# A ring of eleven weight buffers instead of ten, with small tiles joined to make room

### What does this kernel compute?

```python
z = rms_norm(x) @ w_in            # q, k, v, conv value/gate, branch gates a and b
q, k = rms_norm(q), rms_norm(k)   # per head, 3 groups x 4 heads of 64
A = combine_groups([window_attn(q[g], k[g], v[g], WIN[g], DIL[g]) for g in range(3)])
c = causal_dwconv(ua * sigmoid(ub), conv_w) + conv_b                      # width 31
B = silu(layer_norm(c)) @ w_conv_out
x = x + (sigmoid(ga) * (A @ w_att) + sigmoid(gb) * B) @ w_out
g, up = split(rms_norm(x) @ w_gate_up)                                    # 2816 each
y = x + (silu(g) * up) @ w_down
```

### What does the change do?

The ring gets an eleventh buffer of 4 KB per partition. Eight small tiles become slices of three larger ones: `eps`, `ssum` and `quarters` of `small`; `xpsum` and `xproot` of `roots`; the two `zb` and two `za` of `zab`. Every tile is rounded up to 32 bytes per partition, so the joined ones take less. Each chunk from number 10 on is issued when the chunk eleven places earlier has been used. The place of mask, kcT and vc in the queue, `GA0 + NRAW - 1`, moves from behind `XP0 + 1` to behind `XP0 + 2`.

```diff
-NRAW, NW = 10, 3
+NRAW, NW = 11, 3
...
-    eps = perm("eps", [P, 2])
+    small = perm("small", [P, 6 + DS * NH])
+    eps = small[:, 4:6]
...
-    xpsum = perm("xpsum", [P, NXP])
-    xproot = perm("xproot", [P, NXP])
+    roots = perm("roots", [P, 2 * NXP])
+    xpsum, xproot = roots[:, 0:NXP], roots[:, NXP:]
...
-    zb = [perm(f"zb{i}", [P, NGLU]) for i in range(2)]
-    za = [perm(f"za{i}", [P, NGLU]) for i in range(2)]
+    zab = perm("zab", [P, 4, NGLU])
+    zb, za = ([zab[:, 2 * n + i, :] for i in range(2)] for n in range(2))
...
-    ssum = perm("ssum", [P, 4])
-    quarters = perm("quarters", [P, DS * NH])
+    ssum, quarters = small[:, 0:4], small[:, 6:]
```

### What did one profiled run look like?

One profiled execution on the slowest core, in us unless ns is written; L12 is line 12 of the kernel. 1 busy time (PEld: TensorE's weight loads), 2 busy tenths in 40 slices (PEclk: granted clock), 3 DMA queues, 4 the chain that ended last, 5 costly groups with the idle time before them and its releaser, 6 DMA issues.

```text
span 359.9 us, 7749 instructions; the slowest of 8 cores (354.2 to 359.9 us)
## 1 busy us (share of the span) xinstructions
PE 349.2 (97%) x3132; PEld 337.1 (94%) x3132; DVE 191.7 (53%) x555; ACT 115.5 (32%) x236; POOL 7.5 (2%) x13
## 2 busy tenths in 40 slices
PE   8999999999999999999959999999999999999997
PEld 8899999999999999977849899999999999999997
DVE  1337789998999999989682215432222222210000
ACT  2424477544644323537743730130000000000000
POOL 0000020000000000000210000000000000000000
PEclk9999999999999999999998999999999999999999
DMA  7999999589979593299987178888888988889940
GB/s 191 308 334 342 344 335 321 177 270 322 320 156 222 136 240 125 79 310 316 249 254 216 66 245 292 249 288 280 308 295 287 300 290 301 256 258 308 296 143 15
DMA packets 24603, 90.38 MB, mean 251 GB/s; under 512 B 2852, under 2 KB 4388, under 8 KB 24168
## 3 DMA queue, kind: packets, MB, share of 16 engines
q1 hardware_dynamic: 24424, 89.41, 79.8%
q10 hardware_dynamic: 144, 0.48, 0.6%
HBM read 88.27 MB, written 7.08 MB: 265 GB/s over the span
## 4 chain that ended last, share of the span: by engine, by line
PE 67%; DVE 20%; DVEq 6%; issue 3%; DMA 2%; ACT 1%; ACTq 0%; SPq 0%
PE ps L561 58%; DVE conv L1043 11%; DVEq L1038 4%; DMA xg<-xg 2%; DVE wlo L975 2%; DVE xs L995 2%; PE ps L574 2%; PE ps L620 1%; DVE xsq L981 1%; DVE xlo L1005 1%; DVE kT L1033 1%; PE ps L585 1%; ACT xhi L788 1%; PE ps L656 1%; PE ps L668 1%
## 5 line engine op out<-in xcount | busy, mean ns | idle before, releaser
L561 PE MATMUL ps<-nx,raw 128*128 128x132 f32 x704 | 79.5, 276 | 0.0
L561 PEld LDWEIGHTS ps<-nx,raw 128*128 128x128 f32 x704 | 79.4, 190 | 0.0
L1043 DVE SCALAR_TENSOR_TENSOR conv<-ubuf,vx,conv 128x128 f32<-128x128 f32 x240 | 71.8, 347 | 4.7
L561 PEld LDWEIGHTS ps<-xn,raw 128*128 128x128 f32 x384 | 45.5, 193 | 2.2 <-issue 1.7
L561 PE MATMUL ps<-xn,raw 128*128 128x132 f32 x384 | 46.5, 280 | 0.0
L561 PE MATMUL ps<-ax,raw 128*128 128x132 f32 x352 | 39.8, 276 | 0.0
L561 PEld LDWEIGHTS ps<-ax,raw 128*128 128x128 f32 x352 | 39.7, 190 | 0.0
L561 PE MATMUL ps<-xw,raw 128*128 128x162 f32 x256 | 36.5, 302 | 0.4 <-DVE xw L1165 0.3
L561 PEld LDWEIGHTS ps<-xw,raw 128*128 128x128 f32 x256 | 35.6, 189 | 1.1 <-issue 0.5
L533 PE MATMUL ps<-xhi,whi 128*128 128x344 f32 (+3 forms) x96 | 32.0, 333 | 0.0
L535 PE MATMUL ps<-xhi,wlo 128*128 128x344 f32 (+3 forms) x96 | 30.3, 316 | 0.0
(11 more groups left out here) (183 smaller groups left out, 454.1 us busy)
## 6 DMA issues: line engine op xcount, KB each, us to landing
raw<-weights SPq DMA_DIRECT2D x128, 512.0 KB, 5.8
raw<-xp SPq DMA_DIRECT2D x8, 512.0 KB, 8.5
kvs<-cache SPq DMA_DIRECT2D x7, 584.0 KB, 17.9
xs<-x SPq DMA_DIRECT2D x4, 896.0 KB, 13.1
raw<-weights SPq DMA_DIRECT2D x8, 384.0 KB, 4.8
kcT<-kcT SPq DMA_DIRECT2D x1, 1152.0 KB, 8.6
vc<-vc SPq DMA_DIRECT2D x1, 1152.0 KB, 12.0
kvs<-cache SPq DMA_DIRECT2D x1, 1016.0 KB, 18.9
```

The lines of the kernel that those rows point to most:

```text
L561: mm = T.matmul(bank(u), raw[n % NRAW][:, o:o + P], x[:, k, :], start=k == 0, stop=k == nk - 1)
L1043: V.scalar_tensor_tensor(dst, src, w, dst, ALU.mult, ALU.add)
```

### What were the times without the change?

| | before |
|---|---|
| time, median of 3 | 359.18 us |
| profiled execution: time, span of its slowest core | 361.7 us, 359.9 us |
| span of the eight cores | 354.2 to 359.9 us |
| TensorE matmul busy | 349.2 us (97%) |
| VectorE, ScalarE busy | 191.7 us (53%), 115.5 us (32%) |
| DMA | 90.38 MB, mean 251 GB/s |
| idle ahead of the second transposition of probabilities (L656), cores 4, 5, 7 | 0.9, 1.4, 2.2 us |

### What did the forecast say?

TensorE was taken to bound the kernel, busy 349.2 of 359.9 us, the slowest core setting the time. Both waits gone: up to 4.5 us less; only the first: 1 to 2; 2 taken off 359.18 gave 357.2 us, range 354.8 to 359.8.

### Did it help?

Change in run time: +0.41%.

The change made the kernel slower: the median of its undisturbed runs is 360.81 us (360.27 to 361.08) against 359.18 us, a ratio of 1.0041 with a 95% interval of 1.0022 to 1.0061. Runs in which a whole die was slow, or that took over 1.5% more than the fastest of their kernel, are left out of every comparison here, and the rest are called undisturbed.

A forecast was written before the change was run, and what follows sets the result against it.

The forecast's parts named there:

- the wait for xp chunks: ScalarE on core 7, before the row squares: a 0.92 us wait, covered by the change, probably with its 1.6 us clock step.
- the few cores that stand between 165 and 195 us: Slowest core sets the time: cores 4 and 7 span 359.9 and 358.2 us where core 5 takes 354.7.
- The 0.92 us: ScalarE on core 7 at the second transposition of the probabilities, read as waiting for an xp chunk to land.
- 2 us off the time: Whole kernel: 2 us taken off 359.18 us, giving 357.2 us; faster was given 0.58.
- core 4's 3.3 us stand without a releaser: Xp units on core 4: 3.30 us, then 1.7 us of clock loss; given an even chance to go.
- only the first wait gone: Core 7's wait and clock step go but core 4's gap stays: 1 to 2 us less.
- The strongest way to the other side: Shifted transfers put an unexplained 3.3 us gap with its clock step on a late core: 361.5 us; slower given 0.14.
- the joined tiles: Small tiles: forecast to change only addresses; the rival had them cost in VectorE or ScalarE, ratio 1.003 to 1.005, no chance given.
- the late block alone sets both kernels: Xp units, either kernel: released transfers make TensorE's program blocks late; holding them in the kernel before gives ratio 0.98 to 0.99.

### Why was the prediction wrong?

The main cause: the change does free TensorE from the wait for xp chunks (the eight chunks of x rows that stand in for the third group's values, 32 short matmuls each), and TensorE then runs through these xp units on some cores faster than its own program arrives. A 16 KB block of instructions comes late behind the weight transfers, TensorE stands 3 to 4 us, its clock halves for a moment (1.7 us more, on some cores 3.4), and the slowest core ends as late as before or later. With the transfers that the xp units release held back until the last xp unit had ended, the changed kernel took 358.2 us, 0.986 (0.980 to 0.993) of the kernel before on the same chip; without the hold it is 1.003 to 1.004 of it on two other chips.

- That the time is set by the few cores that stand between 165 and 195 us and then lose clock: right. In the profiled execution with the change seven cores span 353.3 to 355.3 us and core 7 359.0.
- That the wait for xp chunks would go: right, but the wait was read from the wrong row. The 0.92 us was a drain in ScalarE's own program, about 1.2 us long in both kernels; ScalarE's wait for the chunk was 3.05 us on that core and 1.7 to 3.3 us on all eight, and the chunk it waited for was the third, which the change moves ahead of the 2.3 MB of cached keys and values. It is gone on seven cores and 0.8 us on one. TensorE's stand before the second transposition fell from 0.9 to 2.5 us to 0.6 us on all eight. It takes both halves: with the eleventh slot alone seven of eight cores kept a stand of 2.4 to 3.1 us there or at the first xp unit, and with the mask and the cached keys and values moved alone five kept 1.5 to 2.2 us.
- That this would take 2 us off the time: wrong; +1.6 us was measured. The step that failed is the even chance that core 4's 3.3 us stand without a releaser would go, as if it had nothing to do with the change. It is a wait for program: TensorE had run out of instructions. With the change it stands again, 3.0 us on core 7 of one chip and 2.8 to 3.9 us on four cores of another, and every such stand ended 1.3 to 1.6 us after a 16 KB packet on the instruction queue had ended.
- How much of it the change brings: of the cores of profiled executions there stood 2 us or more between matmuls at this block 5 of 16 with the change, 3 of 16 with the old order and ring of ten, 2 of 8 with the new order and ring of ten, none of 8 with the old order and ring of eleven, none of 24 where the traffic was held back (in either ring) or thinned. The 5 against 3 are few. That the change itself makes it worse rests more on the times, 1.0041 (1.0022 to 1.0061) on one chip and 1.0032 (1.0000 to 1.0064) on another, and on the clock: on the second chip 25 of 88 cores with the change had a mean clock of 0.991 or less, which is about twice the usual loss, against 6 of 128 before.
- That with only the first wait gone 1 to 2 us would be saved: this does not follow from the rows that were read. In them core 4 is the slowest at 359.9 us, and its stand before the transposition was 0.9 us, of which 0.6 us stay in any case; it would have kept nearly all of its span. Nor did the gain reach the middle of the cores: the median core of the two profiled executions went from 355.35 to 354.4 us, but over 11 executions with the change and 16 before on the second chip it is 357.9 against 357.6 us.
- Why the late block shows once the xp wait is gone is argued, not shown: the wait was also time in which the program caught up. In the xp units 127 matmuls go by in about 4.8 us (from 180.6 to 185.4 us on core 7, a short wait among them), where in the projections 32 take 3.8 us and so 127 some 15, and all the while the chunks keep the DMA engines 90% busy. For it speaks that with the transfers held back 6 of 8 cores of the ring of eleven stood at the block border before this one, and none of 8 with the ring of ten. Against it, two cores of the old order with the ring of ten stood 3.0 and 2.1 us for ScalarE and then 3.0 and 2.5 us for the late block all the same.
- The strongest way to the other side was named: an unexplained gap with its clock step on a late core, 361.5 us. That is nearly what came, but it was held for an accident, and given 14%. A stand that the trace could not explain, of the size of the whole forecast, deserved a question before it got a chance.

The rule in the Trainium skill's page "Runtime: NRT & Kernel Launch", section "Instruction fetch mechanics", is that a sequencer refills its instructions in 16 KiB blocks of 256, over a DMA queue of its own and while it executes the block before. The trace agrees: 25 packets of 16 KB, one per 127 or so matmuls with their weight loads. The same section calls the cost of a block border mostly hidden. Here it is hidden on 36 of 48 cores with full traffic; on the other twelve TensorE stood 0.9 to 4.1 us at this border.

The rivals: the joined tiles are not seen to cost anything (ring of ten with them: 0.9994, 0.996 to 1.0029, stands as before). That the late block alone sets both kernels is refuted: the kernel before with the same hold stayed at 1.0015 (0.9978 to 1.0051), with no late block at this border, because TensorE's stand at the transposition (2.0 to 3.4 us on seven of eight cores) was still there. Only both cures together bring the time down: with the ring of eleven and the new order, holding the transfers back gave 0.986 and thinning them 0.987 (0.982 to 0.992).

What stays open: what makes the first block late, on some cores and not on others of the same program and also where the transfers were held back, and why the block after a late one comes nearly 3 us later even with no traffic. Also how much of the 1.6 us comes from each half of the change: the slot alone measured 1.0008 (0.9966 to 1.005), and the new order alone has only two undisturbed runs.

### What carries over to other kernels?

A wait that goes away sends its engine into the next stretch earlier, and the next limit may be one that the wait had hidden; look at what that stretch needs per microsecond, the program included. Short matmuls use up instructions fast, and where they coincide with a burst of large transfers it can pay to hold the burst until they are over. When a program is timed by its slowest core, read the core that is late and not the median one, over more than one execution, take a wait from a row that names its releaser, and explain its stands before giving them odds.

### What was not expected of the hardware?

The delay of a program block has two parts that add. From the start of a block (its first matmul) to the start of the next block's packet, at the block of the xp units, over nine profiles of eight cores, by the packets' times:

| | block before in time | block before late |
|---|---|---|
| full transfers | median 2.6 us (1.7 to 4.0, 37 cores) | 5.6 us (4.4 to 6.7, 11 cores) |
| held back or thinned | 0.7 us (0.5 to 1.0, 12 cores) | 3.3 us (2.7 to 3.6, 12 cores) |

"Late" means that TensorE stood at the block's own start, by more than 0.15 us between matmuls. Traffic adds 2 us or a little more, a late block ahead 2.6 to 3. This block lasts 4.1 to 5.8 us on 67 of the 72 cores, its wait for VectorE included, and that nearly covers either alone: the stand at the next border is then 0 to 1.1 us. Both together gave 1.0 to 4.1 us on all eleven cores. The clock step cost 1.7 us on 20 of the 24 cores that have one in the nine profiles, whether the stand before it waited for ScalarE or for program, and 3.4 us on the other four (0.66 over ten microseconds). Not every such stand brings it: a core of the kernel before stood 2.5 us between matmuls (by ScalarE) with a step and another 2.8 us without.
